# Pooling columns behind the gate's in a hybrid trunk layer, a fourth residual place, and six value buffers

**Trace summary.** The page is one execution under the profiler, slowest core; times in us unless marked ns, Lnnn a source line. Parts: engine busy times, 40 slices in busy tenths (PEclk is TensorE's granted clock), DMA queues, the critical chain, the costliest instruction groups (busy, mean ns, idle before and its releaser), DMA issues.

```text
span 960.1 us, 14442 instructions; the slowest of 8 cores (948.3 to 960.1 us)
## 1 busy us (share of the span) xinstructions
PE 829.1 (86%) x4812; PEld 409.2 (43%) x4812; DVE 527.7 (55%) x947; ACT 451.7 (47%) x736; POOL 97.6 (10%) x113
## 2 busy tenths in 40 slices
PE   2886498887989749887688999999999999998996
PEld 1343343443534435444333444444444444444662
DVE  3426555765664654675454256663566635665453
ACT  5257756757656643453244434651345514331351
POOL 3015020203001011354300000000000000000000
PEclk9988799999989989998899999999999999998999
DMA  7989999999999999876377150101501013000013
GB/s 149 224 119 128 141 173 135 144 209 133 122 216 153 127 160 317 280 257 207 99 241 242 65 177 22 45 2 44 175 1 45 1 67 110 1 1 2 2 50 119
DMA packets 74104, 117.66 MB, mean 123 GB/s; under 512 B 3927, under 2 KB 51686, under 8 KB 72592
## 3 DMA queue, kind: packets, MB, share of 16 engines
q0 software_dynamic: 45184, 38.31, 31.8%
q1 hardware_dynamic: 28848, 78.43, 25.7%
HBM read 123.19 MB, written 44.95 MB: 175 GB/s over the span
## 4 chain that ended last, share of the span: by engine, by line
PE 56%; DMA 20%; ACT 9%; DVE 7%; issue 7%; POOL 1%; SPq 0%; DVEq 0%; ACTq 0%; POOLq 0%
PE ps L715 16%; PE ps L678 11%; PE ps L682 10%; PE ps L329 9%; DMA x_d<-sb_xr 6%; DMA sb_xr<-x_tok 4%; DMA sb_win<-w_in 4%; PE ps L477 3%; PE ps L695 2%; ACT sb_cbuf L1031 2%; DVE sb_cbuf L1428 2%; DMA sb_xn<-x_tok 1%; DVE sb_mT L1412 1%; DMA o_hgrn_s<-sb_S0f 1%; DVE sb_hT L1121 1%
## 5 line engine op out<-in xcount | busy, mean ns | idle before, releaser
L678 PE MATMUL ps<-sb_hT,sb_wup 128*128 128x512 bf16 x704 | 171.9, 388 | 5.2 <-DMA sb_wup<-up_d 2.5
L682 PE MATMUL ps<-sb_hT,sb_wup 128*128 128x512 bf16 x704 | 167.7, 381 | 0.2 <-DVE sb_mT L1412 0.2
L1031 ACT ACTIVATE sb_cbuf<-ps,sb_prm 128x512 f32<-128x512 f32 x88 | 68.3, 776 | 201.2 <-PE ps L678 104.8
L715 PE MATMUL ps<-sb_wdn,sb_mT 128*128 128x512 bf16 x704 | 158.7, 386 | 0.0
L329 PE MATMUL ps<-sb_hT,sb_win 128*128 128x512 bf16 x512 | 125.4, 408 | 20.8 <-DVE sb_hT L1121 11.9
L678 PEld LDWEIGHTS ps<-sb_hT,sb_wup 128*128 128x128 bf16 x704 | 68.7, 99 | 88.1 <-issue 11.7
L682 PEld LDWEIGHTS ps<-sb_hT,sb_wup 128*128 128x128 bf16 x704 | 69.2, 99 | 85.9 <-issue 5.0
L715 PEld LDWEIGHTS ps<-sb_wdn,sb_mT 128*128 128x128 bf16 x704 | 69.2, 99 | 82.1 <-issue 5.0
L329 PEld LDWEIGHTS ps<-sb_hT,sb_win 128*128 128x128 bf16 x512 | 52.5, 104 | 91.1 <-issue 40.1
L1475 DVE TENSOR_TENSOR sb_xd<-ps,sb_xd 128x512 f32<-128x512 f32 x34 | 23.5, 691 | 86.5 <-PE ps L715 83.7
L1430 DVE SCALAR_TENSOR_TENSOR sb_cbuf<-ps,sb_prm,sb_cbuf 128x510 f32<-128x510 f32 x88 | 65.8, 748 | 9.2
(11 more groups left out here) (244 smaller groups left out, 1009.3 us busy)
## 6 DMA issues: line engine op xcount, KB each, us to landing
up_d<-w_up POOLq DMA_DIRECT2D x22, 512.0 KB, 75.4
sb_wup<-up_d SPq DMA_DIRECT2D x11, 1024.0 KB, 12.2
sb_xr<-x_tok SPq DMA_DIRECT2D x17, 512.0 KB, 11.4
sb_xd<-x_d SPq DMA_DIRECT2D x17, 512.0 KB, 3.8
y_tok<-sb_xd SPq DMA_DIRECT2D x17, 512.0 KB, 2.7
x_d<-sb_xr SPq DMA_DIRECT2D x16, 512.0 KB, 11.9
sb_xn<-x_tok SPq DMA_DIRECT2D x15, 512.0 KB, 11.4
sb_xm<-x_d SPq DMA_DIRECT2D x12, 512.0 KB, 3.8
```

The lines of the kernel that those rows point to most:

```text
L678: ins = pe.e.matmul(pa[:, :], lhsT=wup[:, r, kk, o:o + 128], rhs=hT[:, kk, :], start=(kk == 0), stop=(kk == 7))
L682: ins = pe.e.matmul(pb[:, :], lhsT=wup[:, r, kk, 256 + o:256 + o + 128], rhs=hT[:, kk, :], start=(kk == 0), stop=(kk == 7))
L715: ins = pe.e.matmul(p[:, :], lhsT=m, rhs=wdn[:, kk, c * 512:(c + 1) * 512], start=(kk == 0), stop=(kk == 21))
L1031: act.e.activation(out=cbuf[j % 3][:], in_=banks.of('a', t, j)[:, :], func=AF.Identity, scale=cw(2, j), bias=cb(j)).then_inc(c_id.tick(t, ...
```

**Starting point.**

- median of 3 runs: 960.29 us
- the profiled execution: 961.19 us
- span of its slowest core: 960.1 us (cores 948.3 to 960.1)
- TensorE busy: 829.1 us (86%)
- VectorE busy: 527.7 us (55%)
- ScalarE busy: 451.7 us (47%)
- GpSimd busy: 97.6 us (10%)
- chain that ended last: PE 56%, DMA 20%, ACT 9%, DVE 7%, issue 7%
- DMA share, 0 to 400 us: 0.88 to 1.09 by stretch
- DMA share, 480 to 960 us: 0.21

**Reference program.**

```python
def trunk_layer(x, mem_k, mem_v, pool_hist, pos0, S0, conv_hist, lb, ...):
    h = rmsnorm(x, ln1_g)
    u, q, fp, i, g, qx = jnp.split(h @ w_in, SPLITS, axis=-1)   # 256, 512, 512, 512, 512, 256 columns
    # trailing windows 2, 4, 8, 16 over tokens: mean minus token, a 64x64 map per group, a scale
    o_pool, new_pool = pool_mixer(u, pool_hist, pos0, pool_w, pool_scale)
    # gated linear recurrence, 4 heads, key and value dim 128; per-head RMSNorm, gain, silu(g)
    o_hgrn, new_S = hgrn2_mixer(q, fp, i, g, S0, lb, onorm_g)
    o_x = cross_attn(qx, mem_k, mem_v)                          # 4 heads of 64, 256 memory tokens
    x = x + jnp.concatenate([o_pool, o_hgrn, o_x], axis=-1) @ w_out
    h = rmsnorm(x, ln2_g)
    a, b = jnp.split(h @ w_up, 2, axis=-1)                      # 2816 columns each
    conv = conv_b + sum of 3 causal taps of a
    x = x + (gelu(conv) * b) @ w_down
    return x, new_pool, new_S, new_conv
```

**Modification.** The pooling columns are projected behind the gate's. The pooling's sums and its small map of a prompt tile are made during the projection of the next tile, and those of tile 3 during that of the sample. The head gain is multiplied on VectorE, a head at a time, instead of on GpSimd. The fourth residual block of a tile has a place of its own (`xk`), whose load waits for the decays of the tile that is in work. The sample's values have six places instead of two. Some norms and copies change their order within ScalarE and VectorE, and two FFN weight loads are issued later. The diff, cut:

```diff
+        xk = Region(nc, 77632 + 16384, 77632 + 20480)("xk", [128, 1024])
...
-        Vs = [Q("Vs%d" % i, [128, 2, 2, 256], BF16) for i in range(2)]; PTs = Q("PTs", [128, 2, 512], BF16); s_Ra = Q("s_Ra", [128, 256])
+        Vs = [Q("Vs%d" % i, [128, 2, 2, 256], BF16) for i in range(2)] + [Region(nc, 106304 + 2048 * i, 114496)("Vs%d" % (i + 2), [128, 2, 2, 256], BF16) for i in range(4)]; PTs = Q("PTs", [128, 2, 512], BF16); s_Ra = Q("s_Ra", [128, 256])
         xpc = Region(nc, 188224 + 2944, 188224 + 5888)("xpc", [128, 2, 16, 15])
-        ppo = Region(nc, 188224 + 2944, 188224 + 5888)("ppo", [16, 256])
+        ppo = Region(nc, 188224 + 22848, 212800)("ppo", [16, 256])
...
-        xr_slot = lambda t, s: 0 if (t, s) in ((3, 3), (4, 0)) else out_no[(t, s)] % 3
-        xr_of = lambda t, s: xn[0] if (t, s) == (3, 3) else xr[xr_slot(t, s)]
+        xr_slot = lambda t, s: 0 if (t, s) in ((3, 3), (4, 0)) else s
+        xr_of = lambda t, s: xn[0] if (t, s) == (3, 3) else xk if s == 3 else xr[s]
...
+            pe.wait_ge(d_win[0](0))
+            for j in (2, 3, 4, 5):
+                pe_in(t, j, rotation)
+                if t and j == 3:
+                    pe_onorm(t - 1, 3)
+            pe.wait_ge(d_win[1](0))
+            for j in (6, 7, 8, 9):
+                pe_in(t, j, rotation)
+            if t:
+                pe_pool(t - 1, 0, rotation)
+                pe_pool(t - 1, 1, rotation)
+            pe.wait_ge(d_win[2](0))
+            for j in (14, 15, 16, 17):
+                pe_in(t, j, rotation)
             pe.wait_ge(d_wu(0))
             for j in (0, 1):
                 pe_in(t, j, rotation)
-            if t:
-                pe_onorm(t - 1, 3)
-            for i, group in ((0, (2, 3, 4, 5)), (1, (6, 7, 8, 9)), (2, (14, 15, 16, 17))):
-                pe.wait_ge(d_win[i](0))
-                for j in group:
-                    pe_in(t, j, rotation)
             pe.wait_ge(d_win[3](0))
...
-            for group, j0, n in (('u', 0, 2), ('q', 2, 4), ('f', 6, 4), ('g', 14, 4), ('qx', 18, 2)):
+            for group, j0, n in (('q', 2, 4), ('f', 6, 4), ('g', 14, 4), ('u', 0, 2), ('qx', 18, 2)):
                 p = mix_banks.take(pe, ('in', 4, group), in_set(4, group))
                 for j in range(j0, j0 + n):
                     for kk in range(8):
                         ins = pe.e.matmul(p[:, (j - j0) * 128:(j - j0 + 1) * 128], lhsT=win[:, kk, j * 128:(j + 1) * 128], rhs=hTs[:, kk, :], start=(kk == 0), stop=(kk == 7))
                 ins.then_inc(in_mm.tick(4, group), 1)
-                if group == 'u':
+                if group == 'q':
...
+            for c in range(2):
+                pe_pool(3, c, mix_banks)
...
-            pe_pool(t, 0)
-            pe_pool(t, 1)
             pe_attn_scores(t, 0)
             pe_out(t - 1, 0, 0)
...
-            for j in (0, 1):
-                act_in(t, j)
             if t:
...
+            act_in(t, 0)
             act_exp(t, 0)
             act_ln(t, 2)
-            act_v(t, 0)
+            act_in(t, 1)
             act_exp(t, 1)
             act_ln(t, 3)
+            act_v(t, 0)
             act_v(t, 1)
             act_exp(t, 2)
             act_v(t, 2)
             act_v(t, 3)
             act_exp(t, 3)
+            act_in(t, 18)
+            act_in(t, 19)
...
+        def dve_gain(t, h):
+
+            dve.wait_ge(in_set(t, 14 + h))
+            dve.e.tensor_scalar(out=GS[:, h, :], in0=GS[:, h, :], scalar1=onorm(h), scalar2=None, op0=ALU.mult).then_inc(gain_set.tick(t, h), 1)
...
         def dve_tile(t):
-            dve_pool(t, 0)
             if t:
+                dve_pool(t - 1, 0)
                 dve_onorm(t - 1, 3)
-            dve_pool(t, 1)
-            if t < 3:
-                dve.wait_ge(pool_dve(t, 1, 'd'))
-                dve.e.tensor_copy(out=u[:, :, 0:15], in_=u[:, :, 512:527]).then_inc(u_tail.tick(t), 1)
+                dve_pool(t - 1, 1)
+                dve.wait_ge(pool_dve(t - 1, 1, 'd'))
+                dve.e.tensor_copy(out=u[:, :, 0:15], in_=u[:, :, 512:527]).then_inc(u_tail.tick(t - 1), 1)
             for h in range(4):
                 dve_k1(t, h)
+            if t:
+                dve_pool_out(t - 1, 0)
+                dve_pool_out(t - 1, 1)
+            for h in range(4):
+                dve_gain(t, h)
...
-            dve_pool_out(t, 0)
-            dve_pool_out(t, 1)
+            if t == 3:
+                dve_pool(3, 0)
             dve_out(t - 1, 0, 0)
...
             dve_out(t - 1, 2, 0)
             dve_norm(*ahead[t][1])
             dve_onorm(t, 0)
+            dve_out(t - 1, 2, 1)
             dve_state(t, 2)
-            dve_out(t - 1, 2, 1)
             dve_attn(t, 1)
             dve_mask(t, 3)
             dve_onorm(t, 1)
+            dve_norm(*ahead[t][2])
             dve_state(t, 3)
+            dve_norm(*ahead[t][3])
             dve_out(t - 1, 3, 0)
-            dve_norm(*ahead[t][2])
-            dve_norm(*ahead[t][3])
             dve_onorm(t, 2)
             dve_out(t - 1, 3, 1)
...
+            dve_pool(3, 1)
             dve_onorm(3, 3)
+            dve_pool_out(3, 0)
+            dve_pool_out(3, 1)
...
         def pool_values(g):
-            pool.wait_ge(c_kv('v')); pool.wait_ge(mixh_set(3, 3))
-            if g >= 2:
-                pool.wait_ge(av_mm(g - 2))
-            pool.e.dma_start(out=Vs[g % 2][:], in_=v_d[:, 2 * g:2 * g + 2, :, :]).then_inc(d_vs[g % 2].tick(g), 16)
+            pool.wait_ge(c_kv('v'))
+            if g < 2:
+                pool.wait_ge(mixh_set(3, 3))
+            elif g < 6:
+                pool.wait_ge(x1_out[0](3, 3)); pool.wait_ge(hb_set('n2', 0, 3))
+            else:
+                pool.wait_ge(av_mm(g - 6)); pool.wait_ge(av_mm(1))
+            pool.e.dma_start(out=Vs[g % 6][:], in_=v_d[:, 2 * g:2 * g + 2, :, :]).then_inc(d_vs[g // 2 % 3].tick(g), 16)
...
-        def pool_gain(t):
-
-            pool.wait_ge(in_set(t, 17)); pool.wait_ge(prm_set(0))
-            pool.e.tensor_tensor(out=GS[:], in0=GS[:], in1=prm[:, 98:102].unsqueeze(2).to_broadcast([128, 4, 512]), op=ALU.mult).then_inc(gain_set.tick(t), 1)
...
-                if k == 4:
-                    pool_values(0)
-                    pool_values(1)
-                if 7 <= k <= 9:
-                    pool_values(2 * k - 12)
-                    pool_values(2 * k - 11)
+                if 3 <= k <= 5:
+                    pool_values(2 * k - 6)
+                    pool_values(2 * k - 5)
+                if k == 7:
+                    pool_values(6)
+                    pool_values(7)
...
-            elif n >= 3:
-                sp.wait_ge(x1_out[0](3, 3) if t == 4 else x1_out[slot]((n - 3) // 4, (n - 3) % 4))
-            elif n:
+            elif t == 4:
+                sp.wait_ge(x1_out[0](3, 3))
+            elif s == 3:
+                sp.wait_ge(decay_set(t + 1, 3))
+            elif t:
+                sp.wait_ge(x1_out[s](t - 1, s))
+            else:
                 sp.wait_ge(kt_mm(1)); sp.wait_ge(d_omkv('v'))
...
+                sp_xr(t - 1, 3)
                 sp_x1(t - 1, 0)
-                sp_xr(t - 1, 3)
...
-                if i == 7:
-                    sp.wait_ge(hb_set('n2', 0, 3)); sp.wait_ge(x1_out[0](3, 3))
+                    sp.e.dma_start(out=gf[:], in_=lnf.partition_broadcast(128)).then_inc(d_sc.tick('gf'), 16)
+                if i == 11:
+                    sp.wait_ge(hb_set('n2', 0, 3)); sp.wait_ge(x1_out[0](3, 3)); sp.wait_ge(av_mm(5))
                     sp_dn(7)
```

More of the change, by code:

```diff
@@ L231, in program @@
         onorm = lambda h: prm[:, 98 + h: 99 + h]
-        d_cst, d_gf, d_wkv, d_sc = sig('d_cst', 16), sig('d_gf', 16), sig('d_wkv', 16), sig('d_sc', 16)
+        d_cst, d_wkv, d_sc = sig('d_cst', 16), sig('d_wkv', 16), sig('d_sc', 16)
         consts_set = sig('consts_set'); wbd_zero = sig('wbd_zero')
@@ L244, in program @@
         dn_batch = {7: 0, 8: 0, 0: 1, 3: 2, 9: 2, 10: 2, 1: 3, 2: 3, 4: 3, 5: 4, 6: 4}; dn_full = [8, 0, 10, 4, 6]
-        d_xn = [sig('d_xn%d' % i, 16) for i in range(2)]; d_x0 = [sig('d_x0%d' % i, 16) for i in range(2)]; d_mem = sig('d_mem', 16); d_xr = [sig('d_xr%d' % i, 16) for i in range(3)]
-        x1_out = [sig('x1_out%d' % i, 16) for i in range(3)]
+        d_xn = [sig('d_xn%d' % i, 16) for i in range(2)]; d_x0 = [sig('d_x0%d' % i, 16) for i in range(2)]; d_mem = sig('d_mem', 16); d_xr = [sig('d_xr%d' % i, 16) for i in range(4)]
+        x1_out = [sig('x1_out%d' % i, 16) for i in range(4)]
         d_xm = [sig('d_xm%d' % i, 16) for i in range(2)]; d_xd = [sig('d_xd%d' % i, 16) for i in range(3)]
@@ L258, in program @@
         pool_dve, pool_mm, pool_set, u_tail = sig('pool_dve'), sig('pool_mm'), sig('pool_set'), sig('u_tail')
-        pp_T, pp_set, d_opp = sig('pp_T'), sig('pp_set'), sig('d_opp', 16)
+        pp_T, pp_set = sig('pp_T'), sig('pp_set')
         k1_set, lnf_set, scan_set, ex_set, decay_set = sig('k1_set'), sig('lnf_set'), sig('scan_set'), sig('ex_set'), sig('decay_set')
@@ L275, in program @@
```

(79 more changed lines are left out.)

15 lines of the change are left out of this document (2 added, 13 removed).

**Estimate beforehand.** TensorE was taken to set the pace, busy 829.1 of 960.1 us, its idle time in mixer tiles and sample stage being winnable. 17 + 4 + 6 + 1 - 5 = 23 us off 960.3 gave 937 us, range 922 to 953.

**Outcome.** New time over old: 0.9957, so close to no change.

Over 20 runs of each, the kernel took 955.44 us after the change and 959.42 before; the ratio is 0.9957, with a 95% interval of 0.9939 to 0.9975. The change makes it 0.4% faster, 4 us, where 23 were forecast. In a few executions the cores of one die run at a lower clock and take some per cent longer (two of the 20 of before, 1052.55 and 1061.16 us), and the ratios and intervals here leave those out. The traced run of after took 960.43 us, and the span of its slowest core, which the rows are of, is 959.4 us; the other cores lie between 926.0 and 957.4.

The account below looks back on a forecast made before the run.

Parts of the forecast that it names:

- the allowance for the DMA engines: Up to 400 us: weights may come late when TensorE is earlier; 5 us deducted, together with gains and tile 3's pooling.
- The rival that the prediction named for the other side: Up to the up-projection DMA engines bound; saved waits reappear for its weights, VectorE work costs 4 us: 964 us; slower 0.07.
- the fourth residual block's own place: Mixer tiles: the fourth block's load goes early instead of waiting for the first block's store; 17 of 23.2 us.
- the projection's order: Mixer projection: pooling columns moved give ScalarE time for gates and decays; 4 of 11.7 us waiting for queries.
- The residual chain: Mixer tiles: first block's store, fourth's load, VectorE's addition, then norms and normaliser hold TensorE; 17 of 23.2 us won.
- The clock: Sample stage: TensorE at granted clock 0.83; filling the stage should win 1 or 2 us, 1 in the sum.
- The values' places: Sample stage: six places let the values' loads run ahead of the matmuls; 6 of 10.6 us.
- The costs feared on VectorE: Mixers: gains' multiplication adds 16 VectorE operations on the way to the scans; within the shared 5 us deduction.

**Why the prediction was wrong.**

**The main cause of the small gain is the DMA engines.** The mixer tiles ended 40.2 us earlier on the slowest cores (345.0 to 304.8 us; 32 on the mean of the cores), and the stage after them took 45.2 us longer, because it waited 29.5 us for the up weights and 22.1 us for the samples' keys. Both waits are the work of the casts of the down weights, which are issued at about 220 us and land at about 386. With these casts left out the changed kernel took 900.3 us and the old one 954.0; with them, 955.4 and 959.4. So the change takes 54 us off 954 where the DMA engines have room, and 4 us off this kernel. How much work the casts are is seen from the share of their queue over the whole run of the old kernel, which falls from 31.8% to 26.6% without them: 0.318 x 960.1 - 0.266 x 951.0, or some 52 us of all 16 engines. That where they stand counts, and not only that they exist, is shown by the kernel that makes them all, but later: its time was 1.9% below that of the old kernel (938.3 us), where the change alone gave 0.4%. Leaving the casts out gave 5.7%, so moving them recovers about a quarter of what they take; the rest was still lost, in good part in waits for the keys and states (24.7 and 17.0 us) that share the casts' queue.

**The step that failed was the allowance for the DMA engines.** The prediction gave 5 us for them, the gains and tile 3's pooling together, though it had read the engines' share of 0.88 to 1.09 up to 400 us. What they took was about 50 us, the difference between the change's worth without the casts (54 us) and with them (4). Compute that arrives 40 us earlier meets transfers that are no earlier. The rival that the prediction named for the other side (the saved waits reappear as waits for the up weights) is what happened, with the keys beside them. Its 964 us counted 4 us of VectorE work as a loss, and 4 us were won.

**The old trace had hidden the queue.** There TensorE waited 2.5 us for the up weights in all, and what taking the casts out of the old kernel was worth could not be told from noise (ratio 0.9975, interval to 1.0011). The casts ended at about 362 us (issued by 223.3 us, the longest 138.9 us to land). GpSimd first used the samples' states, behind them on the queue, at 363.5 us, and TensorE at 394.5; the first up-projection began at 382.1 us, some 20 us behind the casts, of which the load itself takes 12 (the median to landing). So GpSimd had no margin and TensorE some 8 us at the up weights. This could be read ahead: the landing of the longest cast beside the first use of what follows it. Even that margin is not a promise, because the landing moved too: with the loads among them, on the slowest cores the casts were issued 2 us earlier and landed 25 us later.

**Two mechanisms hold the loads up.** In 320 to 360 us of the new kernel the two queues sent the same number of packets, 1452 and 1451, but the casts' took 66.2% of the engines' time and the loads' 35.0%. Per packet that is 0.662 x 16 x 40 / 1452 = 0.29 us against 0.15 us. The same holds in each 10 us of it, as in 340 to 350 us:

```profile
q0 software_dynamic: 443, 0.89, 85.7%
q1 hardware_dynamic: 437, 0.35, 19.8%
```

SyncE's queue moved 3.22 MB in the 40 us, and 10.76 MB with the casts left out. The Trainium skill, "DMA: Bandwidth & Descriptors", section "Queues, rings and completion order", says that each engine takes turns between its queues a packet at a time; by that rule a load beside a queue of slow packets is slowed by the time of those packets and not by their bytes, and the equal packet counts here agree. The second mechanism is the queue itself: states issued at 300.4 us behind the casts were first used at 389.0 us, and keys issued at 315.6 us took about 82 us to land. The Trainium skill, "DMA: Bandwidth & Descriptors", section "SWDGE vs HWDGE vs iDMA", has casts during a DMA possible from GpSimd alone; no run here tried another issuer. How the loss divides between the two mechanisms was not measured.

**The gain in the mixers was under-sized, and mostly in one term.** The prediction took 17 us for the fourth residual block's own place and 4 us for the projection's order. Measured to the end of the sample's projection, so that the wait for the normaliser is in it, the mixers won 52.7 us on the slowest cores and 43 on the mean. Without the casts, about 26 of the 35 us won up to that projection's start remained with the place and the norms' new order both taken back; they come from the new projection order with the pooling, the gains, ScalarE's order and the clock that they bring back. That is the term put at 4 us. The waits for the attention's queries, 11.7 us before, vanished whole, and not 4 of them. How the 26 us divide among these was not measured.

**The residual chain was worth about its term, but the place alone is not what earns it.** The same change also puts the last two norms ahead of the addition that waits for the block. Without the casts the place was worth 11 us with the norms behind the addition, and 2 us with them ahead: one of the two is enough. Those runs price it low, because there the block's store and load are quicker: the old kernel waited 1.7 us for the normaliser without the casts and 11.3 with them. Together that makes an estimate of 11 + 9.6, or some 20 us, for place and norm order in the kernel with its casts; no run measured it.

**The clock was left out of the mixers.** The prediction gave 1 to 2 us of clock to the sample stage. A tile before had TensorE busy 65.27 us at a granted clock of 0.93; after, the same tile was 60.40 us at 1.00, with pauses of 3.95 us instead of 11.73. That is up to 5 us a tile beyond the pauses. In the sample stage the clock rose from 0.83 to 0.96 in 440 to 480 us, where the values are worked in both kernels. But with TensorE idle from 340 to 360 us it fell to 0.50, the 1.2 GHz level.

**The values' places won at least what was forecast, as far as the runs show.** The 10.6 us of waiting for values are gone from the list, against 6 forecast, and without casts the stage that holds them is about 12 us shorter (161.4 to 149.0 us; 10 on the mean of the cores). No run took the places back alone, so other parts of the change may have a share in that. With the casts in front this too is spent waiting.

**The costs feared on VectorE were small.** The head gains on VectorE take 0.49 us each. TensorE's waits for VectorE ahead of the attention scores grew from 4.9 to 7.4 us. A cost that was not foreseen came with the place: ScalarE's program waits for that block's store before it writes the samples' gate, for 10.5 us, and TensorE waited 7.9 us for ScalarE's copy of the samples' pooling columns behind it. By the kernel's own offsets the place (bytes 16384 to 20480 of its region) and the gate's buffer (21248 to 23296) do not overlap, so this wait may not be needed; no run left it out.

**What to carry to other kernels.**

Before pricing saved waits in one stage, read when the transfers of the next stage can land at the earliest: the issue time and time to landing of the longest job on each queue, beside the first use of what is queued behind it. Where the DMA share is about 1 all through the stage, expect no more of the saving than the margin between the two, less the time of the load itself (here 20 - 12 = 8 us of 40; 4 us came), unless the transfers that are needed last are also issued last. When two parts of a change remove the same stall, neither can be priced alone; taking back one and then both shows it. And price a part in a kernel with the same traffic: a stall that is made of transfers is shorter where the engines have room.

**What the runs showed of the hardware.**

A cast from memory to memory is priced by more than the bytes that the queue's row counts. Leaving out the casts of the down weights (2816 x 1024 elements) took 5.77 MB and 2880 packets off the queue, which is two bytes an element: the bytes written. In float32 twice as many are read, 4.0 KB a packet. A packet of casts took 0.29 us, and one of the loads beside them, of 2.2 KB, 0.15 us: by the bytes written the cast costs about twice as much, and by the bytes read the same (0.07 us per KB). That the reading sets the price is not shown. With the casts running the core moved 154 GB/s, counted so, in a stretch of 40 us, and 303 GB/s with the casts of the down weights left out, at the same full share of engine time. Two queues that both had work sent equal numbers of packets, 1452 and 1451. And a tile of matmuls that paused for 3.95 us in 64 kept the granted clock at 1.00, while one that paused for 11.73 us in 77 had 0.93.
